# Convolution section of a float32-split backbone: the low weight parts of every fourth filtered block move from GpSimd to VectorE

**Profile.** The page is one execution under the profiler, slowest core; times in us unless marked ns, Lnnn a source line. Parts: engine busy times, 40 slices in busy tenths (PEclk is TensorE's granted clock), DMA queues, the critical chain, the costliest instruction groups (busy, mean ns, idle before and its releaser), DMA issues.

```text
span 3339.9 us, 73196 instructions
## 1 busy us (share of the span) xinstructions
PE 3170.1 (95%) x25580; PEld 2802.5 (84%) x25580; DVE 2220.2 (66%) x4624; ACT 1661.1 (50%) x2929; POOL 152.6 (5%) x90
## 2 busy tenths in 40 slices
PE   8999999999999999999999999999899999669998
PEld 4899998588888999975888889887689999658887
DVE  6678856955555888579555575555558884885555
ACT  6544446754544444467545455232344444765444
POOL 0000000000000000000000056111100000000000
PEclk9999999999999999999999999999999999899999
DMA  8445555366665555544566634000245555026663
GB/s 320 168 168 182 170 180 171 114 203 194 191 206 176 182 182 164 187 163 131 193 219 193 206 117 153 15 3 3 89 145 182 182 170 182 31 94 196 200 194 132
DMA packets 143454, 530.33 MB, mean 159 GB/s; under 512 B 16544, under 2 KB 16688, under 8 KB 141040
## 3 DMA queue, kind: packets, MB, share of 16 engines
q1 hardware_dynamic: 141120, 514.01, 46.7%
q0 software_dynamic: 2224, 14.76, 1.2%
HBM read 522.42 MB, written 6.29 MB: 158 GB/s over the span
## 4 chain that ended last, share of the span: by engine, by line
PE 77%; DVE 13%; issue 6%; ACT 1%; POOL 1%; DVEq 1%; DMA 1%; ACTq 0%; SPq 0%; POOLq 0%
PE pS L1811 11%; PE pS L1813 11%; PE pS L1812 11%; PE pY L1942 10%; PE pY L1946 10%; PE pY L1944 10%; PE pY L2021 3%; DVE raw L1188 3%; DVE gated L1178 2%; PE pS L2021 2%; PE pG L2021 1%; DVE raw L1184 1%; POOL lo L1687 1%; DVE lo L1056 1%; DVE buf L1288 1%
## 5 line engine op out<-in xcount | busy, mean ns | idle before, releaser
L1056 DVE TENSOR_TENSOR lo<-raw,hi 128x1024 fp32r<-128x1024 f32 x824 | 1009.3, 1225 | 772.9 <-ACT hi L556 769.6
L556 ACT CAST hi<-raw 128x1024 fp32r<-128x1024 f32 x872 | 913.4, 1048 | 524.1 <-PE pY L1946 507.8
L1811 PE MATMUL pS<-h_hi,hi 128*128 128x256 f32 x3552 | 1011.6, 285 | 24.2 <-DVE lo L1056 9.8
L1812 PE MATMUL pS<-h_lo,hi 128*128 128x256 f32 x3552 | 1006.1, 283 | 0.0
L1813 PE MATMUL pS<-h_hi,lo 128*128 128x256 f32 x3552 | 1006.0, 283 | 0.0
L1811 PEld LDWEIGHTS pS<-h_hi,hi 128*128 128x128 f32 x3552 | 682.8, 192 | 31.3 <-issue 27.4
L1812 PEld LDWEIGHTS pS<-h_lo,hi 128*128 128x128 f32 x3552 | 683.0, 192 | 0.2
L1813 PEld LDWEIGHTS pS<-h_hi,lo 128*128 128x128 f32 x3552 | 682.7, 192 | 0.0
L1942 PE MATMUL pY<-hi,h_hi 128*128 128x512 f32 x1536 | 474.9, 390 | 7.2 <-DVE h_lo L1242 7.2
L1946 PE MATMUL pY<-hi,h_lo 128*128 128x512 f32 x1536 | 474.9, 391 | 0.0
L1944 PE MATMUL pY<-lo,h_hi 128*128 128x512 f32 x1536 | 474.3, 390 | 0.0
(11 more groups left out here) (312 smaller groups left out, 3102.3 us busy)
## 6 DMA issues: line engine op xcount, KB each, us to landing
raw<-in_blocks SPq DMA_DIRECT2D x872, 512.0 KB, 3.4
gate_mod<-in_mod_wT SPq DMA_DIRECT2D x56, 512.0 KB, 3.6
raw<-in_mod_wT SPq DMA_DIRECT2D x20, 512.0 KB, 8.6
buf<-in_mod_wT SPq DMA_DIRECT2D x20, 512.0 KB, 8.2
buf<-in_keysT POOLq DMA_DIRECT2D x3, 1024.0 KB, 5.5
buf<-in_window SPq DMA_DIRECT2D x2, 1024.0 KB, 11.4
spill_x_res<-buf POOLq DMA_DIRECT2D x2, 1024.0 KB, 4.7
spill_x_h<-buf POOLq DMA_DIRECT2D x2, 1024.0 KB, 6.9
```

The source lines that it names most:

```text
L556: s.copy(hi[slot][:, :, :], raw[slot][:, :, :]).then_inc(hi_ready, 1)
L1056: v.tensor_tensor(lo[slot][:, :, :], raw[slot][:, :, :], hi[slot][:, :, :].bitcast(F32), ALU.subtract).then_inc(lo_ready, 1)
L1811: t_.matmul(out, hi[slot][:, c, :], h_hi[:, c, :], start=(c == 0), stop=False)
L1812: t_.matmul(out, hi[slot][:, c, :], h_lo[:, c, :], start=False, stop=False)
```

**Old kernel.**

| what | value |
|---|---|
| median of 3 runs | 3343.61 us (3339.54 to 3346.23) |
| span of the profiled execution (no other time of it is on record) | 3339.9 us |
| TensorE busy | 3170.1 us (95%) |
| VectorE busy | 2220.2 us (66%) |
| ScalarE busy | 1661.1 us (50%) |
| GpSimd busy | 152.6 us (5%) |
| low parts by GpSimd (L1687) | 48 instructions, 116.2 us, from 1925.8 us on |
| stretch 2044 to 2064 us: TensorE, VectorE, GpSimd busy | 20.00, 14.84, 16.63 of 20 us |
| stretch 2004 to 2024 us: TensorE, VectorE, GpSimd busy | 18.27, 12.38, 12.70 of 20 us |

**Reference program.**

```python
def short_conv(u, w):
    ch = u.shape[-1]
    y = lax.conv_general_dilated(u, w[:, None, :].astype(u.dtype), window_strides=(1,),
                                 padding=[(DN_CONV // 2, DN_CONV // 2)],
                                 dimension_numbers=('NWC', 'WIO', 'NWC'), feature_group_count=ch)
    return jax.nn.silu(y)

def dn_project(h, w_in, conv_w, a_log, dt_bias):
    p = h @ w_in
    qkv = short_conv(p[..., :3 * D], conv_w).astype(jnp.float32)
    ...
```

**Modification.** The loop of four blocks on VectorE (`conv_section`) gets one more step at its end: it waits for the high part of the block that is two ahead of the block just filtered, makes that block's low part (always slot 1 of the ring), and signals a new semaphore, `lo_conv`. In the same loop on GpSimd (`lo_blocks`) the fourth low part falls away; in its place GpSimd waits for `lo_conv`, writes one column of a scratch tile, and with that instruction counts `lo_ready` up. Ten of the low parts that GpSimd made are so made by VectorE; the four that follow the section stay with GpSimd.

```diff
--- before.py
+++ after.py
@@ -362,6 +362,7 @@
         NEG = -3.0e38
 
         consts2_in = sem("consts2_in")
+        lo_conv = sem("lo_conv")
         c_in = sem("c_in")
         ab_mm = sem("ab_mm")
         tap_first = sem("tap_first")
@@ -1346,6 +1347,8 @@
                             if i < 4:
                                 link(ins)
                         ins.then_inc(evacuated, 1)
+                    ve.wait_ge(hi_ready, RING * n + (KD + c0 + RING + 2))
+                    v.tensor_tensor(lo[1][:, :, :], raw[1][:, :, :], hi[1][:, :, :].bitcast(F32), ALU.subtract).then_inc(lo_conv, 1)
                     ch.end(nb // RING)
 
             ve.wait_ge(consts2_in, 16 * 7)
@@ -1679,14 +1682,18 @@
 
 
             pool.wait_ge(lo_ready, KD + AHEAD + RING)
-            def lo_blocks(k, nb):
+            def lo_blocks(k, nb, own):
                 with pool.Fori(0, nb // RING) as n:
-                    for j in range(RING):
+                    for j in range(own):
                         slot = (j + AHEAD) % RING
                         pool.wait_ge(hi_ready, RING * n + (k + j + AHEAD + 1))
                         g_.tensor_tensor(lo[slot][:, :, :], raw[slot][:, :, :], hi[slot][:, :, :].bitcast(F32), ALU.subtract).then_inc(lo_ready, 1)
-
-            lo_blocks(KD, NKV + NIN - RING)
+                    if own < RING:
+                        pool.wait_ge(lo_conv, n + 1)
+                        g_.tensor_tensor(mark[:, 9:10], iota[:, 0:1], iota[:, 0:1], ALU.subtract).then_inc(lo_ready, 1)
+
+            lo_blocks(KD, NKV + 3 * HEADS, RING - 1)
+            lo_blocks(KD + NKV + 3 * HEADS, RING, RING)
             for b, (ph, tiles) in enumerate(BODIES):
                 if ph:
                     for d in range(2):
@@ -1702,7 +1709,7 @@
                 for d in range(2):
                     i = g_.tensor_tensor(KG[:, d], KT[:, tiles[d]], ex[:, b % 2, d, 1].unsqueeze(2).to_broadcast([P, HEADS, P]), ALU.mult)
                 i.then_inc(kg, 1)
-            lo_blocks(KD + NKV + NIN - RING, RING)
+            lo_blocks(KD + NKV + NIN - RING, RING, RING)
             pool.wait_ge(y_res, NC)
             pool.dma_start(a["x_res"], res[0]).then_inc(spilled, 16)
             pool.wait_ge(spilled, 64)
```

**Effect.** New time over old: 1.0092, so slower.

| | before | after |
|---|---|---|
| median | 3344.92 us (4 runs, 3339.54 to 3348.36) | 3373.11 us (4 runs, 3370.42 to 3375.74) |
| ratio after / before | | 1.0092, interval 1.0079 to 1.0104 |
| span of the profiled execution (its own time) | 3339.9 us | 3372.2 us (3374.03 us) |
| TensorE, GpSimd busy | 3170.1, 152.6 us | 3185.5, 130.6 us |
| first to last centre tap of the 40 filtered blocks | 138.39 us (1929.70 to 2068.09) | 162.24 us (1929.33 to 2091.57) |

The kernel became slower by 28 us. In the profiled executions the 40 blocks take 162.24 - 138.39 = 23.85 us longer from the first centre tap to the last, and 2.5 us more are lost between the last tap and the logarithm behind it: 26.4 us. These two executions lie 32.3 us apart, more than the medians.

A forecast was written before the change was run, and what follows sets the result against it. The prediction took TensorE to bound the convolution section, a block every 2.88 us. It summed 14.4 us of stalls, 6 us for late VectorE and -4 us of GpSimd waits to about +16 us: 3360 us, range 3350 to 3372.

The forecast's parts named there:

- This mechanism: Convolution section: the low part waits in VectorE's order behind four dependent taps, so TensorE stands 1.8 us at every fourth block.
- +16 us in all: Whole kernel: 14.4 us of stalls plus 6 us for late VectorE, less 4 us of GpSimd waits, about +16 us.
- The 6 us for the places where VectorE comes late: Behind a normalization or the gate arithmetic: the low part is late too, an estimated 6 us.
- The ordinary pause: Every fourth filtered block: count at 4.7 us against TensorE's 2.88, a 1.8 us stall; 8 x 1.8 = 14.4 us.
- Two of the ten places were covered: Two of ten places in the convolution section: TensorE has work of another kind ahead, which covers the 1.8 us stall.
- The 4 us back from GpSimd's waits: Convolution section: TensorE's waits for GpSimd's low parts, 5.0 us in all, fall away in part, -4 us.
- the way to 3339 us: TensorE late at these blocks anyhow: no new stall, the 5.0 us of GpSimd waits gone, 3339 us; chance of faster 0.04.

**Why the prediction was right in its direction and too low in its size.**

**The main cause.** The prediction said 3360 us, the changed kernel took 3373.1. The change made it 28 us slower than the kernel before because the low part of every fourth block (blocks are counted from 0) now stands in VectorE's order behind the four dependent taps of the block two before it, and TensorE waits for it: 20.4 us of waits for GpSimd's marker, which hands that low part on, between 1940 and 2110 us, where the kernel before waited 5.0 us for GpSimd's low parts. With the subtraction put ahead of the last block's taps the kernel took 3353.8 us in place of 3373.1; with the two low parts that come latest also given back to GpSimd, 3346.8 us (1.0016 of the kernel before), though VectorE still made eight of them. With no low part moved, and GpSimd only made to wait for the same taps, it took 3380.2 us. It is the wait, not the work. This mechanism the prediction had right; the sizes of its terms it had not: +16 us in all, where the filtered blocks and the one behind them lost 26.4 us.

**The step that failed: the sum had no term for TensorE's clock.** It counted a pause as the time that TensorE stands, and nothing for the matmuls behind it. Behind the pause before block 29 the granted clock was 0.50, that is 1.2 GHz, where it had been 1.00, 2.4 GHz, ahead of it; its matmuls started 0.21 us apart in place of 0.12, about 19 of them, and behind the pause before block 13 about 25. With TensorE kept busy through these two pauses the matmuls behind them came 0.12 us apart, the two blocks took 2.47 + 1.99 = 4.5 us less, and the filtered blocks 157.9 us in place of 162.2. At block 21 the slow matmuls cost 1.5 us more: it lost 3.32 us, and 1.82 us in that other kernel, where the same pause was not followed by a fall. Together that is 6.0 us of the 10 by which the sum was too low. Over the section the recorded block matmuls at the slow pace went from 28 to 97, so by an estimate from these rows 69 x 0.093 = 6.4 us. The Trainium skill has this in "TensorE: Matmul & The Clock Gate", section "HAM oscillation": a wait lets the clock fall, and what follows the wait starts slow. This case's trace agrees at the two long pauses, by the same numbers.

**The 6 us for the places where VectorE comes late** out of the normalization and out of the gate arithmetic, an estimate for which the prediction gave no row, came out too low mainly through that clock. With the two ordinary pauses that it had for them this made 9.6 us. By the distances of the centre taps block 13 lost 7.15 us and block 29 lost 7.81, together 15.0; with the pauses filled they lost 4.68 and 5.81, together 10.5, so the pauses by themselves were nearly as long as forecast. VectorE had fallen nearly a whole loop behind there: it began the taps of block 24 8.2 us after that block's centre tap, where 0.74 us is ordinary. In the kernel before, its taps may be late by up to the four PSUM banks before TensorE has to wait; a low part made behind them is waited for at once. With these two low parts given back to GpSimd, the other eight left behind the taps, the filtered blocks took 149.5 us in place of 162.2.

**The ordinary pause was mis-sized by half a microsecond.** The prediction let the count arrive 4.7 us after a centre tap, which the trace shows (4.72, though the handovers and the marker took 0.40 us and not the estimated 0.3, and the subtraction started a little before the last tap's recorded end), and set this against 2.88 us, so 1.8 us of pause. An undisturbed loop lost 5.20 - 2.88 = 2.32 us (blocks 33 and 37). TensorE starts a block ahead of the centre tap of the one before, since that tap waits for the last matmul's result: the last matmul of block 32 began at 2066.26 us, the next was due 0.12 later, which is 2.49 us and not 2.88 behind the centre tap of block 31, and it came at 2068.61, 2.23 us late.

**Two of the ten places were covered, as said.** Block 9 stands behind the matmuls of a norm and block 17 near the start of the latents: distances of 2.52 and 2.92 us between their centre taps and those before, against 2.52 and 2.88 in the kernel before.

**The 4 us back from GpSimd's waits** came about: 5.0 us became 1.9, and blocks 14, 22 and 26, where the other waits had been, took 3.5 us less. That a pause might hide in one that TensorE had anyhow, the way to 3339 us, did not come about: of the 10 low parts eight were waited for.

In sum, by the distances: 14.7 us at the six blocks with an ordinary pause (11 forecast), 15.0 us at the two late ones (10 forecast), 3.5 us back from GpSimd's waits (4 forecast), and 0.2 us at all other blocks. Among these block 12 lost 2.37 us, where TensorE waited for VectorE's taps to free a PSUM bank, and block 10 gained 1.49, since 16 slow matmuls of the kernel before are gone there. That gives the 26.4 us that the two traces differ by in this section.

**What to carry to other kernels.**

Before a piece of work is moved to an engine that has room, ask what stands ahead of it in that engine's order, and how far ahead of its reader that order can run: VectorE's busy share of 66% told nothing of that. Where the new place has less slack than the old (here it leaves one block of TensorE's work, 2.88 us, where GpSimd's order left two), the engine's every delay elsewhere becomes a pause of the bottleneck; look for the spots where the engine is late already. And price a pause on TensorE with the slow matmuls that can follow it: here they cost 1.5 to 2.5 us behind each of three of the eight pauses.

**What the runs showed of the hardware.**

VectorE's lateness at the gate arithmetic was partly GpSimd's doing, in both kernels. The timeline of after, at that place, and below it that of before:

```profile
2034.07 0.28 DVE L1374 TENSOR_TENSOR buf<-buf 128x128 f32<-128x128 f32 x1
...
2034.56 7.28 POOL L1690 TENSOR_TENSOR lo<-raw,hi 128x1024 fp32r<-128x1024 f32 x3
...
2034.72 2.32 DVE L1376 TENSOR_SCALAR buf<-buf 128x128 f32<-128x128 f32 x1
2037.07 2.28 DVE L1379 COPY gT<-buf 128x32 f32<-128x32 f32 x1
...
2039.27 0.24 DVE L1381 COPY gT<-buf 128x16 f32<-128x16 f32 x2
```

```profile
2023.55 0.23 DVE L1373 TENSOR_SCALAR buf<-buf 128x128 f32<-128x128 f32 x1
...
2023.67 7.13 POOL L1687 TENSOR_TENSOR lo<-raw,hi 128x1024 fp32r<-128x1024 f32 x3 [2.84 <-ACT hi L556]
...
2023.81 2.29 DVE L1376 COPY gT<-buf 128x32 f32<-128x32 f32 x1
...
2026.02 2.45 DVE L1378 COPY gT<-buf 128x16 f32<-128x16 f32 x2
```

A copy of 32 columns took 2.28 us in the changed kernel while GpSimd's three subtractions ran, about as long as one of them (2.41). The next two copies, of 16 columns, took 0.24 us together there, and 2.45 us in the kernel before. A 128x128 scalar operation took 2.32 us here and 0.23 in the kernel before, where it began just ahead of GpSimd's subtractions. So the same instruction takes the longer time or the shorter, by how it meets them. The Trainium skill, "SBUF — State Buffer", section "Who interferes with whom", says that copies and scalar operations of VectorE can take ports that it shares with GpSimd, and that the engine that issues first then shuts the other out for its whole instruction; the trace agrees, 2.45 us against 0.24. The taps, which read PSUM and one SBUF tile, kept their 0.48 us beside GpSimd's subtractions.

The fall of the clock was not the same behind pauses of the same length: behind one of 2.15 us (block 21) it was seen in the changed kernel (granted clock 0.55 over the next 3.8 us), and not in the one with the filled pauses (1.00), where it came instead behind a pause of 2.35 us at block 33, and there only after some ten matmuls at the full pace. What decides it is not shown.
